# A PEER router ordered by dense tile, its left one-hots made on VectorE in one instruction per token

## The chip, the core and the metric

One Trainium2 chip, one core of it. Five engines work on their own instruction streams: TensorE (PE in the profile), VectorE (DVE), ScalarE (ACT), GpSimd (POOL) and SyncE (SP, which here only issues transfers). They meet through semaphores. The metric is the device time of one execution of the whole program, in microseconds.

## The reference

Two layers of a diffusion trunk over 512 latent tokens and 256 context tokens of width 1024, all in float32. Each layer is a mixer (HGRN2 and windowed attention, or dense attention) followed by a PEER channel mixer. The change is in PEER alone, which is this, for a block of 128 tokens:

```python
qh = (xb @ w_q).reshape(128, 8, 2, 128)                    # 8 heads, 2 halves
s = jnp.einsum('thpd,hpnd->thpn', qh, sub_keys)            # scores against 128 sub-keys
s1, i1 = lax.top_k(s[:, :, 0], 16)
s2, i2 = lax.top_k(s[:, :, 1], 16)
cand = (s1[..., :, None] + s2[..., None, :]).reshape(128, 8, 256)
sc, ci = lax.top_k(cand, 16)
e = i1[ci // 16] * 128 + i2[ci % 16]                       # 128 experts of 16384 for each token
gate = jax.nn.softmax(sc, axis=-1)
act = gelu(einsum(u[e], xb))
y = einsum(gate * act, v[e])
```

The first layer has 6 token tiles of 128, the second has 4 (its context tokens are no longer needed).

## The kernel before

The two PEER layers are two calls of `peer`. Each sends its tiles down two roads. **Gathered tiles** (3 in layer 0, 2 in layer 1) fetch their picked rows of `u` and `v` by indirect DMA and are worked out on VectorE. **Dense tiles** (3 in layer 0, 2 in layer 1) are computed against all 16384 experts on TensorE, as 128 blocks of 128 experts, with a gate matrix G that is zero where an expert was not picked.

A call has a *front* and a *stream*. The front makes the scores, the picks and G; the stream is the loop over the 128 blocks (`score_block` L2189, `value_block` L2198, GpSimd's product L1660), beside which the gathered tiles' picks are fetched and summed (L1649, L2038, L2010). The stream starts when TensorE has scored all tiles; GpSimd's first fetches wait for `idx`, the picks of the first gathered tile.

The front's parts:

- **Score units.** The 16 query chunks (8 heads, 2 halves) of each tile are cut into units. A unit of a dense tile holds 4 chunks: 64 records of L2138 (queries, from weights that SyncE loads into three buffers, 512 KB each, L1579) and 8 of L2151 (scores), with ScalarE moving each result out of PSUM (L1703, L1710). The last pass takes all remaining gathered tiles at once. `REST` is the index of its first unit.
- **Search and route.** VectorE searches each unit's scores (`search`, L1860 to L1870), then routes the tile (`route_dense`, 13 steps from the candidates to the softmaxed gate, L1885 to L1956), writing first index, second index and gate to `pk`.
- **Turning.** TensorE transposes `pk` (L2166, `turn_picks`), ScalarE copies it to `pT` (L1737).
- **One-hots and G.** For each group of 4 tokens, `hot` makes on VectorE a left one-hot of the first index (L1991) and a right one-hot of the second (L1994), each one instruction of 128x512. ScalarE's `weighted_hot` then multiplies the left one by the gate, token by token (L1745). TensorE multiplies the two (L2179, `build_G`), and ScalarE moves G out (L1756), from where SyncE spills it to DRAM. There are 32 groups for each dense tile, and 3 buffers of one-hots (`HOTS`).

The order is written by hand, the same on each engine. Before: the scores, search and route of **all** dense tiles, then all one-hots, then the first gathered tile, then the rest. Nothing schedules at run time: each engine takes its own list in order and waits at semaphores.

Of the kernel before, what the change touches and what calls it, by code (L numbers as in the profile page):

```python
# [21 lines left out]
P = 128  # L22
# [1371 lines left out]
class PeerPlan:  # L1394


    def __init__(self, layer):
# [35 lines left out]
def peer(core, layer):  # L1433
# [9 lines left out]
    HOTS = 3  # L1443
# [8 lines left out]
    CHUNKS_AHEAD = min(CHUNKS, plan.chunks_done(REST + plan.ahead - 1) + 3)  # L1452
# [3 lines left out]
    with ExitStack() as ctx:  # L1456
# [9 lines left out]
        sc2 = work[:, 3072:7168].rearrange("p (n x) -> p n x", x=512)  # L1466
        rows = work[:, 7168:9216].rearrange("p (a d) -> p a d", a=2)
        hotA = work[:, 7168:8704].rearrange("p (a t n) -> p a t n", a=HOTS, t=4)
        hotB = work[:, 8704:10240].rearrange("p (a t n) -> p a t n", a=HOTS, t=4)
        wqb = work[:, 10240:13312].rearrange("p (a c n) -> p a c n", a=3, c=DC)  # L1470
        scm = work[:, 13312:14336].rearrange("p (a x) -> p a x", a=2)
# [36 lines left out]
                 "fback", "q", "qT", "s", "sc", "found", "rt", "gsub", "gexp", "idx", "pk", "tpk", "pT", "hotA", "hotB", "eqA",  # L1508
# [26 lines left out]
        def unit_scores(n):  # L1535

            p = units[n][0]
            if p < nd:
                x = scm[:, n % 2, :]
            elif p == nd:  # L1540
                x = sc0[:, n - first[nd], :]
            else:
                x = sc2[:, n - REST, :]
            return x[:, 0:units[n][2] * unit_tiles(n) * KEYS]

        @block.sync
        def _(sp):
# [33 lines left out]

            for x in range(CHUNKS_AHEAD):
                load_wq(x)
                if x == 18 and KIND1 < nt:
                    sp.wait_ge(S["fn"], KIND1)
                    norm_rows(1)

            sp.wait_ge(S["added"], nt)
# [13 lines left out]
            for x in range(CHUNKS_AHEAD, CHUNKS):  # L1602
                load_wq(x)
# [73 lines left out]
        def _(act):  # L1677
# [108 lines left out]
            move_units(first[1], first[2])  # L1786
            move_picks(0)
            for p in range(2, nd + 1):
                move_units(first[p], first[p + 1])
            if nd == 3:  # L1790
                gate_exp(2, pk[:, 0, 2])
            move_picks(1)
            move_units(REST, REST + plan.ahead)
            weighted_hot(0)
            for d in range(nd):
                for q in range(32):
                    if d == 1 and q == 31 and nd == 3:
                        move_picks(2)
                    if 32 * d + q + 1 < 32 * nd:
                        weighted_hot(32 * d + q + 1)  # L1800
                    move_G(d, q)
            move_units(REST + plan.ahead, NU)
            gate_exp(nd, gate[:, 0])
# [14 lines left out]
        def _(dve):  # L1818
# [166 lines left out]
            def hot(d, q):  # L1985
# [119 lines left out]
        def _(pe):  # L2105
# [56 lines left out]
            def turn_picks(d, units_before):  # L2162
# [5 lines left out]
                if d < 2:  # L2168
                    pe.wait_ge(S["pT"], d + 1)
# [44 lines left out]
            score_units(first[1], first[2])  # L2214
            turn_picks(0, first[2])
            for p in range(2, nd + 1):
                score_units(first[p], first[p + 1])
            turn_picks(1, first[nd + 1])
            if plan.ahead:
                score_units(REST, REST + plan.ahead)  # L2220
            pe.wait_ge(S["fT"], nt)
            pe.wait_ge(S["gated"], nt)
            build_G(0)
            if nd == 3:
                turn_picks(2, REST + plan.ahead)
            for d in range(1, nd):
                build_G(d)
            pe.wait_ge(S["pT"], nd)
            score_units(REST + plan.ahead, NU)
# [195 lines left out]
```

## Time and profile before

| what | value |
|---|---|
| median of 3 runs | 4451.46 us (4449.87 to 4454.45) |
| the profiled execution | 4453.44 us |
| its span in the trace | 4451.4 us |
| VectorE busy | 3085.2 us (69%) |
| TensorE busy | 3835.7 us (86%) |
| ScalarE busy | 1123.1 us (25%) |
| front of layer 0, from the last transposes of `f` to the stream | 966 to 1307 us |
| stream of layer 0 | 1307 to 2653 us |
| front of layer 1 | 3154 to 3378 us |
| stream of layer 1 | 3378 to 4426 us |

Times in the trace count from the span's start. The span is the traced stretch; the execution is about 2 us longer, and that profiled execution is 2 us above the median of the runs. In the rows, "busy" is the union of a group's instructions, the mean is that of one instruction from start to end (neighbours overlap), and "idle before" is what the engine stood still ahead of them, with what ended it.

### The profile page before, as it was taken

What the parts mean: (1) busy time and instruction counts of PE and PEld (TensorE: products, weight loads), DVE (VectorE), ACT (ScalarE), POOL (GpSimd) and SP (SyncE); (2) the same over time, 40 slices, a digit from 0 to 9 for tenths busy, and PEclk for the clock granted to TensorE, in tenths of its full rate; (3) what the DMA queues carried; (4) which work ended last, traced back from release to release, by engine and by line L of the source; (5) the groups of instructions that cost most, each with busy time, mean ns of one, the idle gap of its engine ahead of it and who ended that gap; (6) DMA issues with size and microseconds to landing.
All of it is one profiled execution on the core that took longest, in us unless ns stands there. A gap on an engine that the chain in (4) does not pass through costs nothing. (4 is left out here: it accounts for less than half of the span.)

```text
span 4451.4 us, 46833 instructions
## 1 busy us (share of the span) xinstructions
PE 3835.7 (86%) x16385; PEld 2566.4 (58%) x16385; DVE 3085.2 (69%) x5492; ACT 1123.1 (25%) x3328; POOL 1616.2 (36%) x1125
## 2 busy tenths in 40 slices
PE   6985679888789989999999996889868889888987
PEld 4875657568564444454444443676756556555654
DVE  5868778468789997797777762153888966666663
ACT  2324323112941111111111112231191111111111
POOL 4225457100015555465555542200002444444431
PEclk7997889999999999999999997989999999999998
DMA  3110046547359999999999991203548999999995
GB/s 129 58 47 1 1 155 200 183 139 231 161 201 406 414 415 408 420 412 419 417 418 416 412 380 53 91 1 106 166 189 334 414 418 416 419 414 417 419 416 201
DMA packets 350600, 1214.99 MB, mean 273 GB/s; under 512 B 24928, under 2 KB 164384, under 8 KB 263328
## 3 DMA queue, kind: packets, MB, share of 16 engines
q0 software_dynamic: 92160, 671.13, 36.1%
q1 hardware_dynamic: 254464, 527.25, 32.6%
q10 hardware_dynamic: 3744, 13.63, 0.8%
q8 instruction: 132, 2.16, 0.2%
q14 instruction: 100, 0.82, 0.1%
HBM read 1160.43 MB, written 51.48 MB: 272 GB/s over the span
## 5 line engine op out<-in xcount | busy, mean ns | idle before, releaser
L2198 PE MATMUL peer_bank<-h,peer_work 128*128 128x512 f32 x2560 | 1199.3, 617 | 183.4 <-POOL peer_work L1660 183.2
L1649 POOL DMA_INDIRECT ring<-in_uv,peer_idx x508 | 728.7, 1434 | 1391.1 <-DVE peer_idx L1968 974.9
L2198 PEld LDWEIGHTS peer_bank<-h,peer_work 128*128 128x128 f32 x2560 | 504.3, 198 | 761.0 <-issue 536.4
L2038 DVE CUSTOM_DVE_ANT_0 ring<-ring,peer_fb 128x1024 f32<-128x1024 f32 x508 | 655.7, 1291 | 41.6 <-DMA ring<-in_uv,peer_idx 40.2
L2189 PE MATMUL peer_bank<-peer_fTD,h 128*128 128x384 f32 (+1 forms) x2048 | 576.7, 435 | 14.5 <-DMA h<-in_uT 13.1
L2189 PE MATMUL peer_bank<-peer_fTD,peer_work 128*128 128x384 f32 (+1 forms) x2048 | 572.2, 433 | 0.0
L2010 DVE SCALAR_TENSOR_TENSOR peer_acc<-ring,peer_wts,peer_acc 128x1024 f32<-128x1024 f32 x313 | 424.0, 1355 | 209.2 <-ACT peer_wts L1722 209.0
L1660 POOL TENSOR_TENSOR peer_work<-ring,peer_work 128x384 f32<-128x384 f32 (+1 forms) x256 | 253.3, 990 | 766.1 <-ACT ring L1763 419.6
L2189 PEld LDWEIGHTS peer_bank<-peer_fTD,h 128*128 128x128 f32 x2048 | 391.5, 191 | 218.8 <-issue 60.4
L2189 PEld LDWEIGHTS peer_bank<-peer_fTD,peer_work 128*128 128x128 f32 x2048 | 389.2, 190 | 203.6 <-issue 61.8
L1763 ACT ACTIVATE ring<-peer_bank 128x384 f32<-128x384 f32 (+1 forms) x256 | 111.6, 436 | 1427.5 <-PE peer_bank L2189 1427.5
L2010 DVE SCALAR_TENSOR_TENSOR peer_work<-ring,peer_wts,peer_work 128x1024 f32<-128x1024 f32 x191 | 261.4, 1369 | 209.5 <-ACT peer_wts L1722 209.3
L1720 ACT ACTIVATE peer_acts<-peer_dots 128x1 f32<-128x1 f32 x640 | 125.4, 196 | 604.4 <-DVE peer_dots L2038 602.8
L2179 PE MATMUL peer_bank<-peer_work 128*128 128x128 f32 x1280 | 187.6, 291 | 80.7 <-ACT peer_work L1745 80.4
L1649 POOL DMA_INDIRECT peer_work<-in_uv,peer_idx x132 | 198.6, 1504 | 82.6 <-DVE peer_acc L2010 32.0
L2179 PEld LDWEIGHTS peer_bank<-peer_work 128*128 128x128 f32 x1280 | 157.6, 194 | 110.8 <-ACT peer_work L1745 106.2
L1745 ACT ACTIVATE peer_work<-peer_work,peer_pT 128x128 f32<-128x128 f32 x640 | 218.1, 488 | 0.8 <-DVE peer_work L1991 0.8
L1722 ACT ACTIVATE peer_wts<-peer_acts,peer_gate 128x1 f32<-128x1 f32 x640 | 188.4, 294 | 20.8
L137 POOL TENSOR_TENSOR att_adalow<-att_ada,att_adahigh 128x1280 fp32r<-128x1280 f32 x40 | 147.3, 3682 | 73.2 <-DVE att_adahigh L133 73.2
L2038 DVE CUSTOM_DVE_ANT_0 peer_work<-peer_work,peer_fb 128x1024 f32<-128x1024 f32 x132 | 169.4, 1283 | 5.5 <-DMA peer_work<-in_uv,peer_idx 5.4
L137 POOL TENSOR_TENSOR proj_wL<-proj_wf,proj_wH 128x1024 fp32r<-128x1024 f32 x38 | 95.4, 2514 | 201.9 <-DVE proj_wH L133 201.9
L2138 PE MATMUL peer_bank<-peer_fTD,peer_work 128*128 128x128 f32 x1280 | 155.6, 280 | 14.6 <-DMA peer_work<-in_wqm 13.6
(288 smaller groups left out, 5112.2 us busy)
## 6 DMA issues: line engine op xcount, KB each, us to landing
h<-in_vb SPq DMA_DIRECT2D x256, 512.0 KB, 9.2
peer_work<-in_wqm SPq DMA_DIRECT2D x144, 512.0 KB, 4.4
h<-in_uT SPq DMA_DIRECT2D x128, 512.0 KB, 9.7
peer_work<-in_uT SPq DMA_DIRECT2D x128, 512.0 KB, 8.3
att_ada<-in_ada_w SPq DMA_DIRECT2D x40, 1024.0 KB, 5.1
gd<-ring SPq DMA_DIRECT2D x40, 1024.0 KB, 3.8
peer_work<-gd SPq DMA_DIRECT2D x16, 1536.0 KB, 32.8
peer_work<-gd SPq DMA_DIRECT2D x16, 1024.0 KB, 26.9
```

What stands on the lines that cost most here:

```text
L137: return engine.tensor_tensor(low.bitcast(F32R), x, high, ALU.subtract)
L1649: nc.gpsimd.indirect_dma_start(ring[plan.slot[p]], None, core.dram[f"uv{layer}"], bass.IndirectOffsetOnAxis(ap=idx[:, g % 2, k:k + 1], axi ...
L1660: nc.gpsimd.tensor_tensor(W[:, j % 3, :].rearrange("p (e t) -> p e t", t=16), gelus[:, j % 4, :].rearrange("p (e t) -> p e t", t=16), g, A ...
L1720: nc.scalar.activation(acts[:, g % 2, k:k + 1], dots[:, g % 2, k:k + 1], ACT.Gelu).then_inc(S["act"], 1)
L1722: nc.scalar.activation(wts[:, g % 2, k:k + 1], acts[:, g % 2, k:k + 1], ACT.Copy, scale=gate[:, g % 2, k:k + 1]).then_inc(S["w"], 1)
L1745: last = nc.scalar.activation(hotA[:, n % HOTS, t, :], hotA[:, n % HOTS, t, :], ACT.Copy, scale=pT[:, d % 2, 2, at:at + 1])
L2010: nc.vector.scalar_tensor_tensor(out=a, in0=v, scalar=wts[:, g % 2, k:k + 1], in1=a, op0=ALU.mult, op1=ALU.add).then_inc(S["acc"], 1)
L2038: nc.vector.tensor_tensor_reduce(u, u, fb[g % 2][:], 1.0, 0.0, ALU.mult, ALU.add, dots[:, g % 2, k:k + 1]).then_inc(S["dot"], 1)
L2138: last = nc.tensor.matmul(bank_q(n)[:, m * ntl * P:(m + 1) * ntl * P], wqb[:, x % 3, c, :], turned_f(p)[:, c, :], start=(c == 0), stop=(c ...
L2179: last = nc.tensor.matmul(bank[:, n % 4, :].rearrange("p (j t) -> p t j", t=4)[:, t, :], hotA[:, n % HOTS, t, :], hotB[:, n % HOTS, t, :], ...
L2189: last = nc.tensor.matmul(bank_s(j)[:, 0:nd * P], u[:, c, :], fTD[:, c, :], start=(c == 0), stop=(c == DC - 1))
L2198: last = nc.tensor.matmul(bank[:, 2 * d + half, :], W[:, j % 3, d * P:(d + 1) * P], v_slot[j % 4][:, half * 512:half * 512 + 512], start=( ...
```

## The change

Four things, in both layers:

1. The left one-hot is compared **and** multiplied by the gate on VectorE, by one `tensor_scalar` per token with two per-partition scalars (index and gate). ScalarE's `weighted_hot` and its semaphore go.
2. The order becomes: for each dense tile, its scores, search and route, then its one-hots and its G. `BEFORE_G` says how many units TensorE and ScalarE work off before each G.
3. `HOTS` goes from 3 to 6, and the buffers move to the ring. The searched scores get 4 buffers instead of 2. Query weights are loaded by SyncE between the spills.
4. The last pass is cut into units of half the size (16 instead of 8 in layer 0, 8 instead of 4 in layer 1), one searched in each block of the stream instead of one in every second. In layer 0 ScalarE's exponential for the first gathered tile moves ahead of the last quarter of them.

```diff
-        self.units = [(p, m, 4 // len(self.passes[p])) for p in range(self.nd + 2)
-                      for m in range(0, 2 * PH, 4 // len(self.passes[p]))]
+        self.size = [4] * (self.nd + 1) + [2 // len(self.passes[-1])]
+        self.units = [(p, m, self.size[p]) for p in range(self.nd + 2) for m in range(0, 2 * PH, self.size[p])]
-        self.ahead = 2 if layer == 0 else 0
...
-    HOTS = 3
+    HOTS = 6
-    CAND2 = [0, 2 * SEARCH2, 44]
+    CAND2 = [0, SEARCH2, 44]
+    AHEAD = 4 if layer == 0 else 0
+    BEFORE_G = [first[1] + 2] + [first[d + 2] for d in range(1, nd - 1)] + [REST + AHEAD]
...
+        hotA = core.ring[:, 6144:9216].rearrange("p (a t n) -> p a t n", a=HOTS, t=4)
+        hotB = core.ring[:, 9216:12288].rearrange("p (a t n) -> p a t n", a=HOTS, t=4)
+        scm = [work[:, at:at + 512] for at in (13312, 13824, 9216, 9728)]
...
             for e in range(NE):
+                if e % 8 == 0:
+                    load_wq_for(BEFORE_G[e // 8])
                 sp.wait_ge(S["Ge"], 4 * (e + 1))
...
-                if 2 <= n < first[nd]:
-                    act.wait_ge(S["found"], n - 1)
+                if 4 <= n < first[nd]:
+                    act.wait_ge(S["found"], n - 3)
...
-            def weighted_hot(n):
-                d, q = divmod(n, 32)
-                act.wait_ge(S["eqA"], n + 1)
-                for t in range(4):
-                    at = 4 * q + t
-                    last = nc.scalar.activation(hotA[:, n % HOTS, t, :], hotA[:, n % HOTS, t, :], ACT.Copy,
-                                                scale=pT[:, d % 2, 2, at:at + 1])
-                last.then_inc(S["hotA"], 1)
...
-                nc.vector.tensor_tensor(hotA[:, n % HOTS], iota128.unsqueeze(1).to_broadcast([P, 4, P]),
-                                        pT[:, d % 2, 0, 4 * q:4 * q + 4].unsqueeze(2).to_broadcast([P, 4, P]),
-                                        ALU.is_equal).then_inc(S["eqA"], 1)
+                for t in range(4):
+                    at = 4 * q + t
+                    last = nc.vector.tensor_scalar(hotA[:, n % HOTS, t, :], iota128, pT[:, d % 2, 0, at:at + 1],
+                                                   pT[:, d % 2, 2, at:at + 1], ALU.is_equal, ALU.mult)
+                last.then_inc(S["hotA"], 1)
...
-            for d in range(1, nd):
-                search_pass(d)
-                for step in range(13):
-                    route_dense(d, step)
             for d in range(nd):
+                if d > 0:
+                    search_pass(d)
+                    for step in range(13):
+                        route_dense(d, step)
                 for q in range(32):
                     hot(d, q)
...
-                if j % 2 == 0 and j // 2 < SEARCH2:
-                    search(REST + j // 2)
+                if j < SEARCH2:
+                    search(REST + j)
...
+            for d in range(nd):
+                lo = first[1] if d == 0 else BEFORE_G[d - 1]
+                score_units(lo, min(BEFORE_G[d], REST))
+                if d == nd - 1 and AHEAD:
+                    score_units(REST, REST + AHEAD)
+                turn_picks(d, BEFORE_G[d])
+                pe.wait_ge(S["fT"], nt)
                 build_G(d)
```

VectorE's list, layer 0, from the end of the route of dense tile 0 (`pk` times `gsum` is its last instruction). Before:

```order
L1954 TENSOR_REDUCE peer_gsum<-peer_pk 128x8
L1955 RECIPROCAL peer_gsum<-peer_gsum 128x8
L1956 TENSOR_TENSOR peer_pk<-peer_pk,peer_gsum 128x128
L1860 MAX peer_top<-peer_work 128x8 x4
L1864 MAX_INDEX peer_topi<-peer_top,peer_work 128x8 x4
L1866 MATCH_REPLACE peer_work<-peer_top,peer_work 128x128 x4
```

And in the changed kernel at the same place (its lines are numbered some 3 lower down to here):

```order
L1990 TENSOR_SCALAR ring<-peer_iota,peer_pT 128x128 x4
L1993 TENSOR_TENSOR ring<-peer_iota,peer_pT 128x512
L1990 TENSOR_SCALAR ring<-peer_iota,peer_pT 128x128 x4
L1993 TENSOR_TENSOR ring<-peer_iota,peer_pT 128x512
L1990 TENSOR_SCALAR ring<-peer_iota,peer_pT 128x128 x4
```

The search of the next dense tile, which stood right behind the route, now stands behind 32 groups of one-hots, each of five instructions instead of two.

TensorE's list, layer 0, from the last transposes of `f` on. Before, up to the first G:

```order
L2138 MATMUL peer_bank<-peer_fTD,peer_work 128x128 x64
L2151 MATMUL peer_bank<-peer_work 128x128 x4
L2138 MATMUL peer_bank<-peer_fTD,peer_work 128x128 x32
L2151 MATMUL peer_bank<-peer_work 128x128 x4
L2138 MATMUL peer_bank<-peer_fTD,peer_work 128x128 x32
L2151 MATMUL peer_bank<-peer_work 128x128 x8
L2166 MATMUL peer_bank<-ident,peer_pk 128x128 x3
L2138 MATMUL peer_bank<-peer_fTD,peer_work 128x128 x64
```

And in the changed kernel:

```order
L2137 MATMUL peer_bank<-peer_fTD,peer_work 128x128 x64
L2150 MATMUL peer_bank<-peer_work 128x128 x8
L2165 MATMUL peer_bank<-ident,peer_pk 128x128 x3
L2177 MATMUL peer_bank<-ring 128x128 x128
L2137 MATMUL peer_bank<-peer_fTD,peer_work 128x128 x64
L2150 MATMUL peer_bank<-peer_work 128x128 x4
L2137 MATMUL peer_bank<-peer_fTD,peer_work 128x128 x32
```

Two units of dense tile 1 still stand ahead of the transposes of `pk`; its other two, with the four of dense tile 2, now stand behind the 128 matmuls of G for dense tile 0. The same happens once more between G of tile 1 and G of tile 2, with the four units of the first gathered tile and four small ones of the rest.

## Rows read from the trace of the kernel before

**Rows 1.** Busy time by stretch: PE, PEld, DVE, ACT, POOL, then PEclk, DMA share, GB/s.

```profile
1307.00:2653.00 1346.00, 1273.24 (x3393) 650.67 (x3392) 1068.95 (x1602) 236.51 (x891) 731.86 (x505) 0.98 1.02 414
3378.00:4426.00 1048.00, 923.85 (x3072) 596.92 (x3070) 691.66 (x1004) 157.82 (x644) 439.77 (x384) 0.94 0.98 399
```

**Rows 2.** Groups by form, ACT, 1100 to 1258: busy, mean ns, idle before.

```profile
L1745 ACT ACTIVATE peer_work<-peer_work,peer_pT 128x128 f32<-128x128 f32 x377 | 127.9, 480 | 0.8 <-DVE peer_work L1991 0.8
L1756 ACT ACTIVATE ring<-peer_bank 128x512 f32<-128x512 f32 x95 | 63.5, 668 | 1.0 <-PE peer_bank L2179 1.0
```

**Rows 3.** Timeline, DVE, the last one-hots of layer 0: start us, us, what.

```profile
1253.13 0.68 DVE L1994 TENSOR_TENSOR peer_work<-peer_iota,peer_pT 128x512 f32<-128x512 f32 x1
1254.16 0.69 DVE L1991 TENSOR_TENSOR peer_work<-peer_iota,peer_pT 128x512 f32<-128x512 f32 x1 [0.35 <-PE peer_bank L2179]
1254.78 0.68 DVE L1994 TENSOR_TENSOR peer_work<-peer_iota,peer_pT 128x512 f32<-128x512 f32 x1
1255.38 0.87 DVE L1860 MAX8 peer_top<-ring 128x8 f32<-128x128 f32 x4
```

**Rows 4.** Groups by form, DVE, 960 to 1320: scalars are constants here.

```profile
L1929 DVE TENSOR_SCALAR peer_sc<-peer_highf 128x128 f32<-128x128 f32 x21 | 3.3, 281 | 0.1
```

**Rows 5.** Timeline, DVE, projection: two per-partition scalars at L601, constants at L588.

```profile
160.96 0.68 DVE L601 TENSOR_SCALAR h<-h,lb 128x768 f32<-128x768 f32 x1
161.56 0.69 DVE L133 CAST proj_wH<-proj_wf 128x1024 fp32r<-128x1024 f32 x1
162.16 0.55 DVE L588 TENSOR_SCALAR h<-ring 128x768 f32<-128x768 f32 x1
```

**Rows 6.** Timeline, PE, front of layer 0.

```profile
981.87 3.84 PE L2138 MATMUL peer_bank<-peer_fTD,peer_work 128*128 128x128 f32 x32 [0.67 <-DMA peer_work<-in_wqm]
...
1006.75 7.49 PE L2138 MATMUL peer_bank<-peer_fTD,peer_work 128*128 128x128 f32 x64 [0.74 <-ACT peer_pT L1737]
...
1043.32 7.45 PE L2138 MATMUL peer_bank<-peer_acc,peer_work 128*128 128x128 f32 x64
...
1079.95 0.49 PE L2166 MATMUL peer_bank<-ident,peer_pk 128*128 128x128 f32 x3
1081.37 14.08 PE L2138 MATMUL peer_bank<-peer_work 128*128 128x256 f32 x64 [0.94 <-ACT peer_pT L1737]
...
1257.91 1.16 PE L2179 MATMUL peer_bank<-peer_work 128*128 128x128 f32 x8 [0.49 <-ACT peer_work L1745]
1258.91 13.98 PE L2138 MATMUL peer_bank<-peer_work 128*128 128x256 f32 x64
...
1306.62 10.59 PE L2189 MATMUL peer_bank<-peer_fTD,h 128*128 128x384 f32 x32 [0.69 <-ACT peer_work L1710]
```

**Rows 7.** Timeline, DVE, front of layer 0.

```profile
980.56 0.29 DVE L1956 TENSOR_TENSOR peer_pk<-peer_pk,peer_gsum 128x128 f32<-128x128 f32 x1
...
1042.75 0.86 DVE L1860 MAX8 peer_top<-peer_work 128x8 f32<-128x128 f32 x4
...
1047.83 0.85 DVE L1860 MAX8 peer_top<-peer_work 128x8 f32<-128x128 f32 x4
...
1090.23 0.69 DVE L1991 TENSOR_TENSOR peer_work<-peer_iota,peer_pT 128x512 f32<-128x512 f32 x1
...
1306.86 0.29 DVE L1954 TENSOR_REDUCE peer_gsum<-peer_gate 128x8 f32<-128x128 f32 x1 [4.81 <-ACT peer_gate L1714]
```

**Rows 8.** Timeline, PE, front of layer 1.

```profile
3172.19 2.05 PE L2138 MATMUL peer_bank<-peer_fTD,peer_work 128*128 128x128 f32 x16 [0.55 <-DMA peer_work<-in_wqm]
...
3338.81 5.52 PE L2138 MATMUL peer_bank<-peer_work 128*128 128x128 f32 x48
3347.00 5.62 PE L2138 MATMUL peer_bank<-peer_work 128*128 128x128 f32 x48 [2.67 <-DMA peer_work<-in_wqm]
```

**Rows 9.** Timeline, DVE, front of layer 1.

```profile
3168.41 0.29 DVE L1956 TENSOR_TENSOR peer_pk<-peer_pk,peer_gsum 128x128 f32<-128x128 f32 x1
...
3335.28 0.87 DVE L1860 MAX8 peer_top<-ring 128x8 f32<-128x128 f32 x4
```

More of the change, by code:

```diff
@@ L1448, in peer @@
     SEARCH2 = NU - REST
-    CAND2 = [0, 2 * SEARCH2, 44]
+    CAND2 = [0, SEARCH2, 44]
     EXP_BLOCK = [0, CAND2[1] + 7, CAND2[2] + 7]
     CHUNKS = 16 * (nd + 2)
-    CHUNKS_AHEAD = min(CHUNKS, plan.chunks_done(REST + plan.ahead - 1) + 3)
+    AHEAD = 4 if layer == 0 else 0
+    BEFORE_G = [first[1] + 2] + [first[d + 2] for d in range(1, nd - 1)] + [REST + AHEAD]
+    PER_UNIT = plan.size[-1]
     upto = plan.upto
@@ L1465, in peer @@
         qT = work[:, 2048:3072].rearrange("p (a n) -> p a n", a=2)
-        sc2 = work[:, 3072:7168].rearrange("p (n x) -> p n x", x=512)
+        sc2 = work[:, 3072:7168].rearrange("p (n x) -> p n x", x=256)
         rows = work[:, 7168:9216].rearrange("p (a d) -> p a d", a=2)
-        hotA = work[:, 7168:8704].rearrange("p (a t n) -> p a t n", a=HOTS, t=4)
-        hotB = work[:, 8704:10240].rearrange("p (a t n) -> p a t n", a=HOTS, t=4)
+        hotA = core.ring[:, 6144:9216].rearrange("p (a t n) -> p a t n", a=HOTS, t=4)
+        hotB = core.ring[:, 9216:12288].rearrange("p (a t n) -> p a t n", a=HOTS, t=4)
         wqb = work[:, 10240:13312].rearrange("p (a c n) -> p a c n", a=3, c=DC)
-        scm = work[:, 13312:14336].rearrange("p (a x) -> p a x", a=2)
+        scm = [work[:, at:at + 512] for at in (13312, 13824, 9216, 9728)]
         fTo = work[:, 14336:16384].rearrange("p (c t) -> p c t", c=DC)
@@ L1507, in peer @@
         names = ("iota", "skT", "rows", "gated", "added", "mixed", "ssq", "std", "fn", "tr", "fT", "hspill", "fspill",
-                 "fback", "q", "qT", "s", "sc", "found", "rt", "gsub", "gexp", "idx", "pk", "tpk", "pT", "hotA", "hotB", "eqA",
+                 "fback", "q", "qT", "s", "sc", "found", "rt", "gsub", "gexp", "idx", "pk", "tpk", "pT", "hotA", "hotB",
                  "G", "Ge", "dot", "act", "w", "acc", "gend", "hb", "S", "gelu", "W", "V", "gates", "home", "tail",
@@ L1538, in unit_scores @@
             if p < nd:
-                x = scm[:, n % 2, :]
+                x = scm[n % 4]
             elif p == nd:
@@ L1580, in load_wq, with load_wq_for @@
                     s_wq[x % 3], 16)
[L1582 to L1586, printed above, removed]
+            loaded = [0]
+            def load_wq_for(units_done):
+                while loaded[0] < min(CHUNKS, plan.chunks_done(units_done - 1) + 3):
+                    x = loaded[0]
+                    load_wq(x)
+                    if x == 18 and KIND1 < nt:
+                        sp.wait_ge(S["fn"], KIND1)
+                        norm_rows(1)
+                    loaded[0] += 1
+            load_wq_for(BEFORE_G[0])
             sp.wait_ge(S["added"], nt)
@@ L1599, in _ @@
             for e in range(NE):
+                if e % 8 == 0:
+                    load_wq_for(BEFORE_G[e // 8])
                 sp.wait_ge(S["Ge"], 4 * (e + 1))
                 sp.dma_start(gd[e], pieces[:, e % 2].rearrange("p j t -> p (j t)")).then_inc(s_piece[e % 2], 16)
-            for x in range(CHUNKS_AHEAD, CHUNKS):
-                load_wq(x)
+            load_wq_for(NU)
             for i in range(2):
@@ L1785, in _ @@
             move_f(nt - 1)
[L1786 to L1794, printed above, removed]
-            for d in range(nd):
+            for d in range(nd):
+                lo = first[1] if d == 0 else BEFORE_G[d - 1]
+                move_units(lo, min(BEFORE_G[d], REST))
+                if d == 2:
+                    gate_exp(2, pk[:, 0, 2])
+                    move_units(REST, BEFORE_G[d])
+                move_picks(d)
                 for q in range(32):
[L1797 to L1800, printed above, removed]
                     move_G(d, q)
-            move_units(REST + plan.ahead, NU)
-            gate_exp(nd, gate[:, 0])
+            move_units(BEFORE_G[nd - 1], NU - SEARCH2 // 4)
+            if layer == 0:
+                gate_exp(nd, gate[:, 0])
+            move_units(NU - SEARCH2 // 4, NU)
+            if layer == 1:
+                gate_exp(nd, gate[:, 0])
             for i in range(2):
@@ L2167, in turn_picks @@
                 last.then_inc(S["tpk"], 1)
-                if d < 2:
-                    pe.wait_ge(S["pT"], d + 1)
+                pe.wait_ge(S["pT"], d + 1)
             def build_G(d):
@@ L2213, in _ @@
             turn_f(nt - 1)
[L2214 to L2221, printed above, removed]
-            pe.wait_ge(S["gated"], nt)
[L2223 to L2226, printed above, removed]
+            pe.wait_ge(S["gated"], nt)
+            for d in range(nd):
+                lo = first[1] if d == 0 else BEFORE_G[d - 1]
+                score_units(lo, min(BEFORE_G[d], REST))
[3 more added lines that the diff above has]
+                pe.wait_ge(S["fT"], nt)
                 build_G(d)
             pe.wait_ge(S["pT"], nd)
-            score_units(REST + plan.ahead, NU)
+            score_units(REST + AHEAD, NU - SEARCH2 // 4)
+            score_units(NU - SEARCH2 // 4, NU)
             pe.wait_ge(S["sc"], NU)
```

## The prediction, made before the changed kernel ran

> **What bounds the kernel now.** I read the stretches first. In both streams the transfer engines are full (DMA share 1.02 and 0.98, 414 and 399 GB/s) [rows 1]. The change leaves their bytes and matmuls alone, so a stream should keep its length (1346 and 1048 us) and only start earlier or later. What counts is when each front ends: on TensorE, when the last unit is scored, and on VectorE, when `idx` of the first gathered tile is ready.
>
> Next the groups inside the one-hot stage, since it is the largest piece of a front. ScalarE is busy there without a break: 377 multiplications by the gate (127.9 us) and 95 moves of G (63.5 us), and it stands still for 1.8 us in 158 [rows 2]. That is its pace for a group of 4 tokens. VectorE's timeline shows the pace: an `L1994` starts at 1253.13 and the next at 1254.78, **1.65 us a group**. Of this VectorE's two one-hots take 0.62 and 0.60, call it 0.605 each start to start, and it waits for the rest, 0.35 of it shown as idle behind TensorE, which itself waits for ScalarE [rows 3]. TensorE needs 1.16 us for its eight records and waits 0.49 [rows 6]. So ScalarE is what the 160 groups (96 and 64) go by, and it is what the edit relieves.
>
> Last, how the fronts are strung. Layer 0: the route of tile 0 ends at 980.9, search and route of tiles 1 and 2 follow with some waiting, one-hots run from 1090.23 to 1255.38 [rows 3, 7], G ends where the next unit starts, 1258.91, and the stream's first matmul is at 1306.62, 47.7 us on [rows 6].
>
> **The price of a group on VectorE.** The left one-hot becomes four instructions of 128x128, each with two per-partition scalars. No row has just that. With constants, seven of L1929, same size, same kind: 21 of them take 3.3 us in three runs of seven, so (1.10 - 0.28) / 6 = 0.137 us start to start [rows 4]. What two per-partition scalars add: L601 with them takes 0.68 us, L588 of the same 768 elements with constants 0.55, so 0.13 by the rounded rows; L601 to its follower is 0.60, more than L588's whole 0.55 [rows 5]. The extra is therefore not hidden behind a neighbour. I take 0.125, so 0.26 for each, and a group costs VectorE 4 x 0.26 + 0.605 = **1.645 us**. The bounds: 0.137 each (scalars free) gives 1.15, under TensorE's 1.16; 0.33 each (no doubled element rate: at L1991's 0.605 us for 512 elements, 64 element times are at most 0.07 more) gives 1.93. I stay at 1.645 since L601 is the only row with this form of operands. ScalarE then has one move of 0.67 us a group and is out of it; so the stage trades a wait of 0.43 us on VectorE for work of 0.43 us, and gains nothing by itself.
>
> Here a rule of the Trainium skill speaks against me. "VectorE: DVE Perf Modes", section "The TRN2 errata — SBUF-src ops pay a fixed extra latency per instruction", prices a VectorE instruction from SBUF at 58 cycles plus elements over the mode's factor: 122 cycles for 128 elements at a factor of two, an estimate of 0.127 us each and 1.11 us a group. The trace agrees for constants (0.137) [rows 4] and not for L601 [rows 5]: 58 + 384 cycles would be 0.46 us where its follower starts 0.60 us on. The sum by that rule would be that of the second rival below.
>
> **The order.** It makes TensorE and VectorE take turns. I lay the new lists out in time, on the old clock up to 980.9.
>
> Prices: a unit of four chunks on TensorE 9.15 us (1006.75 to 1043.32 for four) [rows 6]; a small unit of the rest 3.95 (the 47.7 us behind G are the work of 12) [rows 6]; flushing the last unit of a string 0.9; starting a string right behind a spill 1.6, from the 2.67 us that TensorE waited for weights in layer 1, where about 1 is usual [rows 8]. A search of one unit 5.1 (1042.75 to 1047.83), four 20.3, four and a route 47.5 (1042.75 to 1090.23), so a route 27.2 [rows 7]. Turning `pk` 1.4 (1079.95 to 1081.37) [rows 6]. TensorE ends G 1.3 behind VectorE's last one-hot.
>
> Layer 0:
> - TensorE has the queries of two units at 985.7 [rows 6], their scores at 987.4, the turn at 988.8. VectorE waited 7.9 from 980.9 [rows 7]. One-hots of tile 0: 32 x 1.645 = 52.6, to 1041.4; G to 1042.7.
> - TensorE then has six units: 54.9 + 0.9 + 1.6, to 1100.1. VectorE searches the two that are ready, to 1051.6, and **waits** for the third's scores: 1042.7 + 2 x 9.15 + 1.6 + 0.9 + 0.6 = 1064.1; the fourth's come at 1073.3; search to 1078.4, route to 1105.6, turn to 1107.0. Idle here: 12.5 + 4.1 + 1.4.
> - One-hots of tile 1 to 1159.6, G to 1160.9. TensorE: four units, four small, 36.6 + 15.8 + 2.5, to 1215.8. VectorE is done searching and routing at 1207.1, so it is TensorE that is late; turn to 1217.2, VectorE idle 10.1.
> - One-hots of tile 2 to 1269.8 (before 1255.4). G to 1271.1 (before 1258.9): +12.2 for TensorE and its stream. VectorE's 51.5 us to the sum at 1306.86 held a wait of 4.81 for ScalarE's exponential [rows 7], which the earlier place of it takes away: `idx` comes 14.4 - 4.8 = 9.6 later.
>
> The gain of the order is there: the old 109.4 us from 980.9 to 1090.2 held two times 47.5 and so 14.4 of waits, and the old one-hots took 165.2 where 96 x 1.65 are 158.4, so 6.8 at their start. But the 36 us in which VectorE now waits for scores or turns (7.9, 18.0, 10.1) are more: queries stood ahead of the one-hots and were covered; now half of them stand behind a G that VectorE has already finished feeding.
>
> Layer 1, the same way: scores of two units at 3176.0 [rows 8], turn 3177.4 (VectorE since 3168.7 [rows 9]), one-hots to 3230.0, G 3231.3, third unit's scores 3252.7, fourth's 3261.9, search 3267.0, route 3294.2, turn 3295.6, one-hots to 3348.2 (before 3335.3 [rows 9], +12.9), G to 3349.5 (before 3338.8 [rows 8], +10.7).
>
> TensorE and transfers start each stream +12.2 and +10.7, picks +9.6 and +12.9; I take the means, 10.9 and 11.8.
>
> Costed at nothing: six buffers (VectorE never waits for TensorE at 1.645 against 1.16; with three it would be the same), SyncE's loads between spills (three chunks stand ready, the 1.6 is what is left), halved searches in the stream (16 x some 0.15 us on a VectorE that is idle for 277 us of the 1346 [rows 1]; if it had no slack, 2 us a layer).
>
> **The sum**: 4453.4 (profiled execution; span 4451.4) + 10.9 + 11.8 = 4476.1. That execution is 2 us above the median, so the median should be **4474 us**, 0.5% slower. From one row to the next the scalars' price (0.12 to 0.13) moves it 3 us and the strings' starts 5 more each way: its own range is 4462 to 4488.
>
> **The rivals.** All but the last go by one figure, what one gated compare costs start to start; 0.01 us of it is 6.4 us of time, and 0.225 is where the change breaks even (22.7 / 640 = 0.035 less).
> - Only one scalar is paid for, the other hidden by the neighbour: 0.20 each, group 1.405, 160 x 0.24 = 38 less: 4436. For it: the instructions follow each other without a wait, as L1929's do. Against: L601's follower. 0.13.
> - Scalars are free (0.137 each): TensorE's 1.16 becomes the pace, 160 x 0.485 = 78 less: 4396. For it: rows 4. Against: both rows of 768 elements. 0.11. (It is the time that the Trainium skill's "VectorE: DVE Perf Modes" leads to, by the section named above.)
> - The compare runs at one element a cycle: 0.33 each, group 1.93, 160 x 0.28 = 45 more: 4519. For it: an instruction with a compare and two scalars is in no row. Against: L1929 has a compare and its 0.137 is too short for it. 0.08.
> - The streams swallow the delay: picks have eight slots of lead, TensorE waits 73 us in the first stream [rows 1] and might make up for it; 4451 to 4456. Against: transfers are full, bytes are the same. 0.08.
>
> The forecast has 0.57; 0.03 is left for what I have not thought of. **Chances:** what a measurement here can tell from no change is 0.2%, 9 us. Faster is the first two and a little more, 0.25; the same is the last rival and the forecast's low edge, 0.11; slower 0.64. **Range:** leaving out the free scalars and the full-price compare (0.19) it goes from under the first rival to over the forecast's edge: 4425 to 4500.
>
> **What the new profile would show.** The compares at 0.26 us start to start and no idle between groups, 1.645 a group; if it is 1.4 or 1.16, the price was wrong and the first or second rival holds. ScalarE idle between moves of G. VectorE waiting twice for scores in the searches of tile 1 (12 and 4 us) and once for TensorE's turn ahead of tile 2 in layer 0 (10 us); if it does not wait there, units are cheaper than I think. First stream matmul near 1319 and 3388; `idx` some 10 to 13 late; 1346 and 1048 us of stream. A stream shorter than that by 10 would make the prediction wrong though every step of the front held.

## The result

The changed kernel is slower: 4459.6 us against 4447.75 us (medians of 20 runs each), ratio 1.0028, 95% interval 1.0021 to 1.0034. That is 12 us; 22 were forecast (4474, range 4425 to 4500). The traced execution of it took 4454.2 us (span 4452.3), so the two traces stand only 1 us apart where the medians stand 12. What is read from the traces is therefore the length of the parts, not the whole.

| part | before | after | forecast |
|---|---|---|---|
| layer 0, end of tile 0's route (L1956, L1953) to first stream matmul | 326.1 | 332.2 | 338.3 |
| layer 0, stream to the last gathered tile's sum | 1420.5 | 1420.8 | as before |
| layer 1, the same start to first stream matmul | 209.3 | 213.9 | 220.0 |
| layer 1, stream | 1048.1 | 1044.0 | as before |

The fronts are 10.8 us longer, which is close to the 12 of the medians. The traced execution of the changed kernel hides it: it reached the end of tile 0's route 4.4 us earlier (976.2 for 980.6; the traces of all the kernels below range from 974.6 to 980.4), and its second stream was 4.1 shorter. A second trace of it, below, has the same fronts within 1 us each and a second stream of 1047.4.

Busy time by stretch of the changed kernel, columns as in [rows 1]: both streams, as full as before.

```profile
1308.40:2655.00 1346.60, 1270.87 (x3392) 650.15 (x3392) 1067.41 (x1585) 235.31 (x884) 723.14 (x503) 0.97 1.02 413
3382.60:4427.00 1044.40, 920.14 (x3072) 594.78 (x3072) 697.80 (x1006) 159.06 (x645) 440.54 (x384) 0.93 0.99 401
```

VectorE's timeline in the one-hot stage of tile 0 of the changed kernel, against [rows 3]: four gated compares take 1.03 us, from 984.85 to the right one-hot at 985.88, the right one-hot 0.60, and nothing stands between groups. Start to start a group is 1.63 us; it was 1.65.

```profile
984.85 1.11 DVE L1990 TENSOR_SCALAR ring<-peer_iota,peer_pT 128x128 f32<-128x128 f32 x4 [8.34 <-ACT peer_pT L1746]
985.88 0.68 DVE L1993 TENSOR_TENSOR ring<-peer_iota,peer_pT 128x512 f32<-128x512 f32 x1
986.48 1.11 DVE L1990 TENSOR_SCALAR ring<-peer_iota,peer_pT 128x128 f32<-128x128 f32 x4
987.51 0.68 DVE L1993 TENSOR_TENSOR ring<-peer_iota,peer_pT 128x512 f32<-128x512 f32 x1
```

The same timeline at the seams of layer 0, against [rows 7]. A "turn" is TensorE's transposes of `pk` with ScalarE's copy to `pT`. The route of tile 0 ends, and VectorE waits 8.3 us for `pT`; the search of tile 1 waits 9.66 for its third unit and 3.87 for its fourth; then 1.5 for the turn; ahead of tile 2's one-hots 7.74, because TensorE is late.

```profile
976.21 0.29 DVE L1953 TENSOR_TENSOR peer_pk<-peer_pk,peer_gsum 128x128 f32<-128x128 f32 x1
...
1056.84 0.88 DVE L1857 MAX8 peer_top<-peer_work 128x8 f32<-128x128 f32 x4 [9.66 <-ACT peer_work L1719]
...
1065.89 0.87 DVE L1857 MAX8 peer_top<-peer_work 128x8 f32<-128x128 f32 x4 [3.87 <-ACT peer_work L1719]
...
1099.76 1.11 DVE L1990 TENSOR_SCALAR ring<-peer_iota,peer_pT 128x128 f32<-128x128 f32 x4 [1.52 <-ACT peer_pT L1746]
...
1207.16 1.11 DVE L1990 TENSOR_SCALAR ring<-peer_iota,peer_pT 128x128 f32<-128x128 f32 x4 [7.74 <-ACT peer_pT L1746]
...
1259.25 0.87 DVE L1857 MAX8 peer_top<-ring 128x8 f32<-128x128 f32 x4
```

TensorE's timeline, against [rows 6]. A "string" is the run of score units that TensorE works off between two G. The string behind the first G runs from 1038.09 to 1093.1, then it waits 5.23 for `pk`; the second string ends at 1206.10 with the transposes, and there it is TensorE that VectorE waits for. G is done at 1260.40, the stream starts at 1308.43.

```profile
1038.09 5.52 PE L2137 MATMUL peer_bank<-peer_fTD,peer_work 128*128 128x128 f32 x48
1045.66 7.41 PE L2137 MATMUL peer_bank<-peer_fTD,peer_work 128*128 128x128 f32 x64 [2.05 <-DMA peer_work<-in_wqm]
...
1055.12 1.06 PE L2150 MATMUL peer_bank<-peer_work 128*128 128x128 f32 x8
...
1091.05 2.01 PE L2150 MATMUL peer_bank<-peer_work 128*128 128x128 f32 x16
1098.29 0.90 PE L2165 MATMUL peer_bank<-ident,peer_pk 128*128 128x128 f32 x3 [5.23 <-DVE peer_pk L1953]
...
1153.00 5.52 PE L2137 MATMUL peer_bank<-peer_acc,peer_work 128*128 128x128 f32 x48
...
1206.10 0.49 PE L2165 MATMUL peer_bank<-ident,peer_pk 128*128 128x128 f32 x3
...
1260.40 7.07 PE L2137 MATMUL peer_bank<-peer_work 128*128 128x256 f32 x32
...
1308.43 10.59 PE L2187 MATMUL peer_bank<-peer_fTD,h 128*128 128x384 f32 x32 [0.47 <-ACT peer_work L1719]
```

In layer 1, against [rows 8]: G ends at 3345.48 and the stream starts at 3382.64. Both traces' last transposes of `f` lie within 0.4 us of each other there.

```profile
3345.48 5.52 PE L2137 MATMUL peer_bank<-peer_work 128*128 128x128 f32 x48
...
3382.64 7.17 PE L2187 MATMUL peer_bank<-peer_fTD,h 128*128 128x256 f32 x32 [0.47 <-ACT peer_work L1719]
```

### The profile page after: what moved, and what is told of

It is laid out like the page before. It is cut to its first block and busy times, and to the rows that moved or that the text cites. A ratio compares the mean times of both kernels' runs of the same rounds, so it can differ in the third digit from the quotient of the medians.

```text
span 4452.3 us, 46731 instructions
## 1 busy us (share of the span) xinstructions
PE 3827.3 (86%) x16385; PEld 2568.4 (58%) x16385; DVE 3139.8 (71%) x5972; ACT 960.6 (22%) x2712; POOL 1609.2 (36%) x1125
## 5 line engine op out<-in xcount | busy, mean ns | idle before, releaser
L2009 DVE SCALAR_TENSOR_TENSOR peer_acc<-ring,peer_wts,peer_acc 128x1024 f32<-128x1024 f32 x313 | 419.6, 1341 | 203.9 <-ACT peer_wts L1731 203.6
L2009 DVE SCALAR_TENSOR_TENSOR peer_work<-ring,peer_wts,peer_work 128x1024 f32<-128x1024 f32 x191 | 261.0, 1367 | 195.1 <-ACT peer_wts L1731 194.9
L2177 PE MATMUL peer_bank<-ring 128*128 128x128 f32 x1280 | 187.4, 293 | 82.7 <-issue 69.4
L2177 PEld LDWEIGHTS peer_bank<-ring 128*128 128x128 f32 x1280 | 163.0, 200 | 107.7 <-DVE ring L1990 91.7
L1990 DVE TENSOR_SCALAR ring<-peer_iota,peer_pT 128x128 f32<-128x128 f32 x640 | 177.6, 341 | 26.5 <-ACT peer_pT L1746 26.5
## 6 DMA issues: line engine op xcount, KB each, us to landing
peer_work<-gd SPq DMA_DIRECT2D x16, 1024.0 KB, 26.7
```

What stands on the lines that cost most here:

```text
L1990: last = nc.vector.tensor_scalar(hotA[:, n % HOTS, t, :], iota128, pT[:, d % 2, 0, at:at + 1], pT[:, d % 2, 2, at:at + 1], ALU.is_equal, A ...
L2009: nc.vector.scalar_tensor_tensor(out=a, in0=v, scalar=wts[:, g % 2, k:k + 1], in1=a, op0=ALU.mult, op1=ALU.add).then_inc(S["acc"], 1)
L2177: last = nc.tensor.matmul(bank[:, n % 4, :].rearrange("p (j t) -> p t j", t=4)[:, t, :], hotA[:, n % HOTS, t, :], hotB[:, n % HOTS, t, :], ...
```

## The experiments

"Front" below is the sum of the two fronts of the table in the traced execution (535.3 us before, 546.1 after). Ratios are to runs of the kernel before on the same chip, with a 95% interval; differences in us are worked out from them, and 0.001 of the ratio is 4.4 us.

### The gate alone (e1_gate_only)

The kernel before with the changed `hot` and without `weighted_hot`; order, buffers, units as before.

```diff
-                nc.vector.tensor_tensor(hotA[:, n % HOTS], ... ALU.is_equal).then_inc(S["eqA"], 1)
+                for t in range(4):
+                    at = 4 * q + t
+                    last = nc.vector.tensor_scalar(hotA[:, n % HOTS, t, :], iota128, pT[:, d % 2, 0, at:at + 1],
+                                                   pT[:, d % 2, 2, at:at + 1], ALU.is_equal, ALU.mult)
+                last.then_inc(S["hotA"], 1)
```

> Order, buffers and units of the kernel before; only the left one-hot is compared and gated on VectorE, one instruction per token, and ScalarE's multiplication goes. Theory A (the gated compare is neutral to slightly good, the order costs): a group goes from 1.65 to 1.63 us (160 x 0.02 = 3.5 us), and with ScalarE's link out of the chain the stage starts and ends faster; layer 0's stage was 168.7 us from the first one-hot to the end of G and becomes 96 x 1.63 + 2 = 158.5, layer 1's was 107.6 and becomes 105.5: 12 us less in all, ratio 0.9973. Rival B (the gated compare is what made the changed kernel slower, the order is free or good): ratio 1.003 or more.

Measured: 4433.1 us, ratio 0.997 (0.996 to 0.998), 13 us faster; front 526.8, 8.6 less. Rival B falls: the gated compare is a gain in the old order. That the time met the expected 12 us is in part luck: from the first one-hot to the end of G layer 0 took 162.6 us, not the expected 158.5 (before 168.7). What VectorE waited for in this kernel between 960 and 1310:

```profile
DVE peer_top L1848 <- ACT peer_work L1710: 14.8, 3, 6.9
DVE ring L2028 <- DMA ring<-in_uv,peer_idx: 4.4, 1, 4.4
DVE peer_work L1981 <- PE peer_bank L2169: 4.3, 1, 4.3
DVE peer_gsum L1942 <- ACT peer_gate L1714: 2.4, 1, 2.4
DVE peer_work L1981 <- ACT peer_pT L1737: 0.7, 1, 0.7
```

Columns: us in total, times, longest. In the kernel before, VectorE waited for TensorE in the one-hots 38.1 us in 89 pieces, the longest at their start:

```profile
DVE peer_work L1991 <- PE peer_bank L2179: 38.1, 89, 6.8
```

Here it waited once, 4.3 us, also at the start. By about that much the stage fell short of the expected gain: TensorE was still scoring two units of the gathered tile (to 1094.53) when VectorE had filled its three buffers, which is a wait of the old order and not of ScalarE's link.

### The order alone (e2_order_only)

The changed kernel with the left one-hot gated on ScalarE, one group ahead of G's move, as before.

```diff
                 for q in range(32):
+                    if q + 1 < 32:
+                        weighted_hot(32 * d + q + 1)
                     move_G(d, q)
```

> The changed kernel (order by dense tile, six buffers, small units), but the left one-hot is gated on ScalarE as before. Theory A: the order costs what the changed kernel lost, and ScalarE's link adds a start and an end of about 3 us at each of the five G stages besides 160 x 0.02: ratio about 1.005, 20 us or more over before. Rival B: ratio 1.000 or under.

Measured: 4461.84 us, ratio 1.0031 (1.0019 to 1.0043), 14 us slower where 20 or more were expected; rival B (1.000 or under) falls. The front is 558.5, 23 us over before, but `idx` came only 0.9 and 8.2 us later (counted from the route of tile 0): VectorE, six groups ahead of TensorE, was done early, so picks started ahead of the blocks. The time lies between the two marks, and the traced first stream was 5 us shorter than before (1415.3 for 1420.5). No run shows why.

### No gate (e3_no_gate)

The changed kernel with a plain compare, so every pick of a dense tile weighs 1.

```diff
-                for t in range(4): ... tensor_scalar(..., ALU.is_equal, ALU.mult)
+                nc.vector.tensor_tensor(hotA[:, n % HOTS], ... ALU.is_equal).then_inc(S["hotA"], 1)
```

> The changed kernel with the left one-hot not multiplied by the gate at all: one compare of 128x512 as before, no instruction in place of the gate, so every pick of a dense tile has weight 1. VectorE's group is 1.21 us. Theory A (VectorE's price of the gated compare is the pace of the stage, and what the front gains the whole gains): 160 x 0.42 = 67 us less than the changed kernel, about 55 less than before, ratio 0.988. Rival C (the streams swallow a change of the front): a third of that or less, ratio 0.996 or more.

Measured: 4392.43 us, ratio 0.9878 (0.9863 to 0.9893), 54 us under before and 67 under the changed kernel; front 480.7, 54.7 less. This is what theory A expected; the front itself is 65.4 under the changed kernel's. Rival C falls: a gain of the front reaches the end of the kernel whole.

### The gate shared between two engines (e4_split)

Order and units as before, six buffers.

```diff
-                nc.vector.tensor_tensor(hotA[:, n % HOTS], iota128... [P, 4, P] ..., ALU.is_equal).then_inc(S["eqA"], 1)
+                nc.vector.tensor_tensor(hotA[:, n % HOTS, 0:3], iota128... [P, 3, P] ..., ALU.is_equal).then_inc(S["eqA"], 1)
+                for t in range(3, 4):
+                    nc.vector.tensor_scalar(hotA[:, n % HOTS, t, :], iota128, <index>, <gate>, ALU.is_equal, ALU.mult)
...
             def weighted_hot(n):
-                for t in range(4):
+                for t in range(3):
```

> Order and units of the kernel before, six buffers in the ring, and the gate shared: three tokens of a group are compared in one instruction and gated on ScalarE, the fourth is compared and gated on VectorE. Theory A: VectorE 0.47 + 0.26 + 0.605 = 1.33 us a group, ScalarE 3 x 0.29 + 0.47 = 1.35, TensorE 1.16, so the pace is 1.35 where it was 1.65: 160 x 0.30 = 48 us less, ratio 0.989. If another link (the round trip over the buffers, the spills) sets the pace, it stays near 1.65 and the ratio near 1.

Measured: 4401.75 us, ratio 0.9902 (0.9887 to 0.9917), 44 us faster than before and the fastest of the kernels that leave nothing out. Its timelines in the one-hots of layer 0, VectorE's and then ScalarE's:

```profile
1139.89 0.56 DVE L1991 TENSOR_TENSOR ring<-peer_iota,peer_pT 128x384 f32<-128x384 f32 x1
1140.37 0.34 DVE L1996 TENSOR_SCALAR ring<-peer_iota,peer_pT 128x128 f32<-128x128 f32 x1
1140.62 0.68 DVE L1998 TENSOR_TENSOR ring<-peer_iota,peer_pT 128x512 f32<-128x512 f32 x1
1141.25 0.56 DVE L1991 TENSOR_TENSOR ring<-peer_iota,peer_pT 128x384 f32<-128x384 f32 x1
```

```profile
1139.90 0.59 ACT L1756 ACTIVATE ring<-peer_bank 128x512 f32<-128x512 f32 x1
1140.38 0.97 ACT L1745 ACTIVATE ring<-ring,peer_pT 128x128 f32<-128x128 f32 x3
1141.26 0.58 ACT L1756 ACTIVATE ring<-peer_bank 128x512 f32<-128x512 f32 x1
```

A group takes 1.36 us on both: they are level. One gated compare is 0.25 (1140.37 to 1140.62).

### The small units alone (e5_small_units)

The kernel of the first experiment with the changed kernel's last units, searches and exponential.

```diff
+        self.size = [4] * (self.nd + 1) + [2 // len(self.passes[-1])]
-                if j % 2 == 0 and j // 2 < SEARCH2:
+                if j < SEARCH2:
```

> Order of the kernel before with the gated compare on VectorE (as e1_gate_only), and with the half-sized last units, one search a block and the earlier exponential of the changed kernel. Theory A (the order alone costs): as e1_gate_only, ratio 0.997, perhaps 2 us less, since idx of layer 0 no longer waits for the exponential. Rival D (the small units are a part of the loss): 1.000 or more.

Measured: 4433.82 us, ratio 0.9979 (0.9971 to 0.9988); front 522.9. Against the first experiment the front is 4 us shorter and the time not: their intervals overlap (0.996 to 0.998). No cost or gain of the small units in time was measured. Rival D falls. What is left between this kernel and the changed one is the order, the buffers (of one-hots and of scores) and the weights' loads: 0.9979 to 1.0028, **22 us**, and 23.2 in the front.

### Units inside G (e6_interleaved)

The changed kernel, where TensorE and ScalarE take two units of the next string behind groups 4 and 18 of each G but the last (SyncE's loads of their weights moved along).

```diff
+    INSIDE = (4, 18)
+    def inside(d, q, ask, answer):
+        if d < nd - 1:
+            for k, at in enumerate(INSIDE):
+                if q == at:
+                    ask(BEFORE_G[d] + k)
+                if q == at + 1:
+                    answer(BEFORE_G[d] + k)
...
                     last.then_inc(S["G"], 1)
+                    inside(d, q, queries, key_scores)
```

> The changed kernel, but TensorE and ScalarE work off two units of the next string inside each G but the last, behind its groups 4 and 18, in time in which TensorE waits for one-hots (0.47 us a group). Theory A (what the order costs is VectorE's idle time for scores that stand behind a G): the waits of 9.7 and 3.9 us in layer 0's search of tile 1, of 9.9 and 4.5 in layer 1's, and 6 of the 7.7 ahead of tile 2 go, 34 us in all: ratio about 0.995, level with or a little under e1_gate_only. Rival: if it is not these waits, it stays at the changed kernel's 1.003.

Measured: 4428.37 us, ratio 0.9966 (0.9954 to 0.9978); 28 us under the changed kernel by the ratios, of the 34 expected; front 523.1, 23 less. VectorE's waits in layer 0, 960 to 1320, first of the changed kernel and then of this one:

```profile
DVE ring L1990 <- ACT peer_pT L1746: 17.6, 3, 8.3
DVE peer_top L1857 <- ACT peer_work L1719: 13.5, 2, 9.7
```

```profile
DVE ring L2003 <- ACT peer_pT L1758: 10.3, 3, 7.2
DVE ring L2050 <- DMA ring<-in_uv,peer_idx: 9.7, 4, 7.3
DVE ring L2003 <- PE peer_bank L2190: 6.8, 2, 5.0
```

The wait for scores (13.5 in two pieces in the changed kernel) is gone from the list, that for `pT` went from 17.6 to 10.3. New is 6.8 for TensorE. Its timeline and then VectorE's show the longer piece: the last chunk of the first hosted unit waited 3.59 us for weights, and at 1005.15 VectorE had waited 5.04, its six buffers full.

```profile
1000.54 2.88 PE L2150 MATMUL peer_bank<-peer_fTD,peer_work 128*128 128x128 f32 x16 [3.59 <-DMA peer_work<-in_wqm]
1003.21 1.91 PE L2190 MATMUL peer_bank<-ring 128*128 128x128 f32 x8
```

```profile
1005.15 1.12 DVE L2003 TENSOR_SCALAR ring<-peer_iota,peer_pT 128x128 f32<-128x128 f32 x4 [5.04 <-PE peer_bank L2190]
```

So the idle time for scores that stood behind a G is what the order costs, and it can be had back without giving the order up. The sums over both layers say the same. VectorE's waits in the front for scores, turns and TensorE are 54.4 us in the changed kernel, 30.3 in the kernel of the small units (old order) and 27.5 here; their fronts are 546.1, 522.9 and 523.1. Less its waits each front is 492 to 496 us. The buffers here are those of the changed kernel, and the weights' loads stand between the spills as there, so neither is what it lost.

### Both together (e7_interleaved_split)

The kernel with units inside G, and in it the shared gate, one group ahead of G's move; a hosted unit's move stands behind both.

```diff
-                for t in range(4):
+                nc.vector.tensor_tensor(hotA[:, n % HOTS, 0:3], iota128... [P, 3, P] ..., ALU.is_equal).then_inc(S["eqA"], 1)
+                for t in range(3, 4):
...
                 for q in range(32):
+                    if q + 1 < 32:
+                        weighted_hot(32 * d + q + 1)
                     move_G(d, q)
```

> e6_interleaved with the gate shared as in e4_split (three tokens on ScalarE, one on VectorE). A group goes from 1.63 to 1.35, but TensorE then has only 0.2 to 0.3 us a group in which to hide its two units (18 us in 32 groups), so some 8 us come back at each hosting G: 160 x 0.28 - 24 = 21 us less than e6_interleaved, ratio about 0.990; if the units hide fully, 0.985.

Measured: 4422.25 us, ratio 0.9958 (0.9946 to 0.997). From 0.9966 that is some 4 us, not 21, and the intervals overlap; the front is 514.1, 9 less. VectorE's waits in layer 0, 960 to 1320, had a new first row:

```profile
DVE ring L2013 <- PE peer_bank L2204: 28.2, 12, 7.7
```

ScalarE's timeline behind the first hosted unit, and then TensorE's, show how it came about.

```profile
1003.70 0.60 ACT L1724 ACTIVATE peer_work<-peer_bank 128x512 f32<-128x512 f32 x1 [9.67 <-PE peer_bank L2164]
1004.20 0.97 ACT L1766 ACTIVATE ring<-ring,peer_pT 128x128 f32<-128x128 f32 x3
```

```profile
1005.35 1.06 PE L2204 MATMUL peer_bank<-ring 128*128 128x128 f32 x8
1007.07 1.16 PE L2204 MATMUL peer_bank<-ring 128*128 128x128 f32 x8 [0.66 <-ACT ring L1766]
1008.42 1.16 PE L2204 MATMUL peer_bank<-ring 128*128 128x128 f32 x8 [0.20 <-ACT ring L1766]
```

ScalarE stood 9.67 us waiting to move the queries, with the gate multiplications of the following groups queued behind. After the unit TensorE found two groups gated; from the third on it waited for ScalarE, and the stage went at ScalarE's 1.36 with nothing to catch up from. Expected was only TensorE's lack of slack. This is read from the trace; no run moved ScalarE's queue to test it.

### Small units and the shared gate (e8_split_small)

The kernel with the shared gate, and in it the changed kernel's last units and searches.

```diff
+        self.size = [4] * (self.nd + 1) + [2 // len(self.passes[-1])]
-        self.ahead = 2 if layer == 0 else 0
+        self.ahead = 4 if layer == 0 else 0
-                if j % 2 == 0 and j // 2 < SEARCH2:
+                if j < SEARCH2:
```

> e4_split with the half-sized last units, one search a block and the earlier exponential. Theory A: as e4_split or 3 us less, ratio 0.989 to 0.990.

Measured: 4405.73 us, ratio 0.9913 (0.9899 to 0.9926), as the shared gate alone within the intervals.

### The changed kernel again (a2_after_again)

The same kernel once more, for a second trace.

> The changed kernel once more, unedited, for a second trace. Its time before was 12 us over before in the medians, while the one traced execution of each stood 1 us apart. If the front is what differs and the rest is spread from execution to execution, this trace has the same front (332 us from the end of tile 0's route to the first stream matmul in layer 0, 214 in layer 1) and other lengths elsewhere; ratio 1.003.

Measured: ratio 1.0026 (1.0017 to 1.0034). Fronts 331.3 and 213.4, streams 1419.6 and 1047.4: the fronts repeat within 1 us, the second stream is back near the length of before, and the route of tile 0 ended at 980.1. So the closeness of the first pair of traces was spread outside the fronts.

### The buffers (e9_three_buffers, e10_before_six)

First three of them in the changed kernel:

```diff
-    HOTS = 6
+    HOTS = 3
```

> The changed kernel with 3 one-hot buffers instead of 6. Theory A: VectorE is the pace at 1.63 us a group and TensorE follows within one, so three buffers do as well: ratio 1.003, as the changed kernel. Rival: the buffers count, and it is 5 us or more slower than the changed kernel.

Measured: ratio 1.0024 (1.0015 to 1.0034), front 547.2. In the changed kernel the one-hot buffers are no part of the loss, nor of a gain.

Then six in the kernel before:

```diff
-    HOTS = 3
+    HOTS = 6
-        hotA = work[:, 7168:8704]...
+        hotA = core.ring[:, 6144:9216]...
```

> The kernel before with 6 one-hot buffers in the ring instead of 3. Theory A: ScalarE is the pace at 1.65 us a group whatever the buffers; VectorE only runs ahead by three groups more and begins the search behind the stage some 5 us earlier: ratio 0.999 to 1.000. Rival: the round trip over three buffers is the pace, and six of them bring 1.65 down towards 1.4: ratio 0.992.

Measured: ratio 0.9995 (0.9986 to 1.0004), front 532.8. ScalarE sets the old pace, and more buffers don't change it.

Front in the one trace against time by the ratio, all as differences to before in us:

| kernel | front | time |
|---|---|---|
| changed | +10.8 | +12 |
| changed, again | +9.4 | +12 |
| gate alone | -8.6 | -13 |
| order alone | +23.2 | +14 |
| no gate | -54.7 | -54 |
| shared gate | -42.1 | -44 |
| small units alone | -12.4 | -9 |
| units inside G | -12.3 | -15 |
| both together | -21.2 | -19 |
| small units and shared gate | -42.5 | -39 |
| three buffers | +11.9 | +11 |
| before, six buffers | -2.5 | -2 |

Time follows the front within 5 us in all of them but the order alone.

## Why the prediction was wrong

The direction, the places of the waits and the streams were right. The size was not: +22.7 forecast, +12 measured. The fronts were 10.8 us longer where 22.9 were forecast (12.2 + 10.7), and they show which terms were too large.

- **The prices of TensorE's strings: the step that failed.** I charged six units 54.9 + 0.9 + 1.6 = 57.4 us, the 0.9 for the last scores and the 1.6 for weights that are late at a string's start. Measured, 1038.09 to 1093.1: 55.0. The row of four units from which the 9.15 came ended with its last scores and held its waits for weights, so I charged both a second time. These are TensorE's rows of the kernel before inside that stretch, 1006.75 to 1043.32:

```profile
1015.22 5.79 PE L2138 MATMUL peer_bank<-peer_fTD,peer_work 128*128 128x128 f32 x48 [0.98 <-DMA peer_work<-in_wqm]
1021.42 2.05 PE L2138 MATMUL peer_bank<-peer_fTD,peer_work 128*128 128x128 f32 x16 [0.41 <-DMA peer_work<-in_wqm]
...
1028.89 3.84 PE L2138 MATMUL peer_bank<-peer_fTD,peer_work 128*128 128x128 f32 x32 [0.95 <-DMA peer_work<-in_wqm]
...
1039.59 2.05 PE L2138 MATMUL peer_bank<-peer_fTD,peer_work 128*128 128x128 f32 x16 [0.35 <-DMA peer_work<-in_wqm]
1041.47 2.01 PE L2151 MATMUL peer_bank<-peer_work 128*128 128x128 f32 x16
```

  For the third unit's scores I counted two whole units and both extras, 21.4 us behind G with ScalarE's move. They need the queries of two units and the scores of one: TensorE started them at 1055.12, and VectorE searched on at 1056.84, 18.8 us behind G. So VectorE's wait for the third unit was 9.7 and 9.9 us in the two layers where 12.5 was forecast for each, and ahead of tile 2 it was 7.7 for 10.1: 7.8 us together. The first turn of layer 1 took 1.3 less than forecast, and the other waits were 0.1 to 0.5 off. All waits for scores and turns: 31.1 us for 36.0 in layer 0, 23.3 for 26.7 in layer 1 (7.4, 9.9, 4.5, 1.5), 8.3 us of the overshoot.
- **The pace.** 1.645 forecast, 1.63 measured (1.628 over the 32 groups from 984.85 to 1036.94). Over 160 groups that is 2.7 us of the overshoot. Gated compares at 0.26 each were right; the rivals at 0.20, 0.137 and 0.33 fell. Some of that was luck: the two rows whose difference gave the 0.125 differ in more than scalars, as L588 has one operation and one constant where L601 has two of each.
  The rule of the Trainium skill that I had weighed ("VectorE: DVE Perf Modes", section "The TRN2 errata — SBUF-src ops pay a fixed extra latency per instruction") leads to 0.127 us each, an estimate; the trace does not agree, the four take 1.03 us.
- **Behind the last G of layer 1.** TensorE took 37.2 us to the stream where it had taken 38.9: 1.7 less, for which the sum had no term. Most of that is not the half-sized units but spread from trace to trace: the second trace of the changed kernel took 38.3 there and the one with three buffers 38.6.
- The three together are 12.7, and the fronts were 12.1 under the forecast.
- **The exponential.** As forecast, the 4.8 us in front of `idx` went: from the last one-hot to `idx` 47.5 us. `idx` came 3.5 and 8.7 late (9.6 and 12.9 forecast), mostly by the same error.
- **Streams.** Unchanged as forecast, and the rival by which they swallow the delay fell: the fronts of all thirteen traces range over 78 us, while the first stream stays within 1415 to 1422 and the second within 1044 to 1050.
- **The trade.** That relieving ScalarE gives nothing by itself was wrong in the old order: the gate alone brought 13 us. The front shows 8.6 of them: ScalarE's link in the chain had cost the start and the end of the stage and not only its pace. I had named the 6.8 us at the start of the old one-hots a gain of the order. Only some 2.5 of them went with the gate; the other 4.3 stayed in the old order, since TensorE was scoring the gathered tile's units there. What is left for the order is the 22 us of the small units' experiment. Where they lie the waits show: VectorE waits 31.1 + 23.3 us for scores and turns in the new order, and waited 14.2 + 14.8 in the searches of the kernel before and 3.3 for a turn.
- **The forecast's own range.** 4462 to 4488 was wider than its reasons, which sum to 8 us each way. The measured median lies below both ranges.

Not settled: why the time of the order alone (e2) follows `idx` more than the first block, and the some 4 us by which the time of the gate alone lies under its front, about as much as one side of its interval.

## What to carry to other kernels

Moving one engine's work behind a stage that another engine feeds does not overlap the two; it makes them take turns, unless the moved work is put **inside** that stage in pieces that the buffers cover. Before relieving an engine that sets a pace, sum up the reliever's own instructions: here 0.43 us of wait became 0.42 us of work, while a split of the work 3 to 1 over the two engines took 18% off the pace. And when an average per unit is read from a stretch, look at what the stretch's last row already holds before adding starts and flushes.

## What the runs showed of the hardware

Per-partition scalars are not free on VectorE: a compare and multiply of 128x128 with two of them starts its follower 0.257 us later (1.03 for four), and with constants in their place 0.137 [rows 4], in unbroken runs without any wait. That is some 0.06 us for each scalar. A single one costs as much in the gathered tiles of the changed kernel's trace: an instruction with two tensors of 128x1024 in SBUF takes 1.14 us from start to start without a scalar (L1843) and 1.20 with one (L2009).

The element rate shows between two rows with two scalars each: 0.257 us for 128 elements and 0.60 for 768 [rows 5], so some 0.54 ns an element, an estimate, where instructions with two tensors take 1.04 ns (0.605 us for 512, 1.14 for 1024). So the compare seems to run at the doubled rate too; no run varied its length alone.
